# Pairs of probabilities, earlier value copies and a moved key tile in a hybrid decoder step

### What is the reference?

```python
def hybrid_layer(x, mem_k, mem_v, s_gla, s_hgrn, conv_buf, lb, p):
    h = rmsnorm(x, p['norm_mix_g'])
    z = h @ p['w_in']                      # queries, keys, values, gates
    ...
    o_mix = jax.nn.sigmoid(mix_a) * o_gla + jax.nn.sigmoid(mix_b) * o_hgrn
    x = x + (o_mix @ p['w_out']).astype(x.dtype)
    hx = rmsnorm(x, p['norm_xattn_g'])
    mq = (hx @ p['w_mem_q']).reshape(B, L, MEM_HEADS, MEM_DH)
    sc = jnp.einsum('blhd,bmhd->bhlm', mq, mem_k).astype(jnp.float32) * (MEM_DH ** -0.5)
    pr = jax.nn.softmax(sc, axis=-1).astype(mem_v.dtype)
    mo = jnp.einsum('bhlm,bmhd->blhd', pr, mem_v).reshape(B, L, D_MODEL)
    x = x + (mo @ p['w_mem_o']).astype(x.dtype)
    ...
    x = x + (act @ p['w_ffn_down']).astype(x.dtype)
```

### What was edited?

In the memory attention the transposed probabilities were written to PSUM and copied to SBUF head by head, 4 times; now two heads are transposed into one bank and copied together, 2 times, and the first pair is turned one step later. Value copies (`keep_values`) of groups 2 and later are put ahead of the split of their step on ScalarE. Memory key tile 9 is moved from in front of w_out to between its blocks 1 and 2. In group 6 (NG - 2) key tiles 2 and 3 of the next group come earlier against the values and block quarters; in the groups whose successor is HGRN the scores of the next group come one block quarter later; and `mem_roots` comes one list entry earlier against the scores' mark, which is itself one later.

```diff
--- before.py
+++ after.py
@@ -217,11 +217,16 @@
         else:
             between(2)
         mixer_value(g, 0)
-        some(1)
+        if g != NG - 2:
+            some(1)
         between(2 if g + 1 < NG else 3)
+        if g == NG - 2:
+            some(1)
+            between(3)
         mixer_value(g, 1)
         some(1)
-        between(3 if g + 1 < NG else 4)
+        if g != NG - 2:
+            between(3 if g + 1 < NG else 4)
         mixer_value(g, 2)
         some(1)
         if g + 1 < NG:
@@ -230,16 +235,17 @@
         if g + 1 < NG:
             some(1)
             mark("outputs", g)
-            some(2)
+            some(3)
             mark("scores", g + 1)
-            some(1)
     mark("outputs", NG - 1)
     mem_key(5)
     mark("sums", NG - 1)
-    for t in range(6, 10):
+    for t in range(6, 9):
         mem_key(t)
     for b in range(4):
         moving("w_out", b * CW, CW, BWO + b)
+        if b == 1:
+            mem_key(9)
     for t in range(10, 13):
         mem_key(t)
     moving("w_mem_q", 0, CW, BMQ)
@@ -411,8 +417,8 @@
     dve[e + 4].append(("mem_mean", 0))
     act[e + 4].append(("mem_root", 0))
     dve[e + 5].append(("mem_scale", 0))
-    pe[e + 8].append(("mem_roots", 0))
-    dve[e + 8].append(("mem_roots", 0))
+    pe[e + 7].append(("mem_roots", 0))
+    dve[e + 7].append(("mem_roots", 0))
     for t in range(KT):
         dve[TILE_AT[24 + t]].append(("mem_key", t))
     e = MARKS["sums", NG - 1]
@@ -452,8 +458,8 @@
     for b in range(2):
         for lst in (act, dve):
             lst[CACHED["ck", 0]].append(("softmax", b))
-        pe[CACHED["ck", 0] + 2].append(("turn_probs", b))
-        act[CACHED["ck", 0] + 2].append(("keep_probs", b))
+    pe[CACHED["ck", 0] + 3].append(("turn_probs", 0))
+    act[CACHED["ck", 0] + 3].append(("keep_probs", 0))
     norm(0, BLOCK_END[BWO + 3] + 1)
 
     for b in range(NUP):
@@ -467,7 +473,7 @@
 
 def comes_first(what, arg):
 
-    return what == "mixed_low" and arg[1] >= 2 or what == "keep_block" and BWO <= arg < BUP
+    return what == "mixed_low" and arg[1] >= 2 or what == "keep_block" and BWO <= arg < BUP or what == "keep_values" and arg >= 2
 
 
 def is_last_query(i):
@@ -866,7 +872,7 @@
             def mem_mixed(e):
 
                 if e < 2:
-                    pe.wait_ge(S("probs_kept"), MH)
+                    pe.wait_ge(S("probs_kept"), MH // 2)
                     pe.wait_ge(S("tokens_turned"), 8)
                 else:
                     pe.wait_ge(S("heads_low"), e - 1)
@@ -1102,8 +1108,7 @@
                 att_scores(2, at)
                 merge(BMO - 1)
                 att_scores(3, at)
-                turn_probs(2)
-                turn_probs(3)
+                turn_probs(1)
                 for e in range(4):
                     mem_mixed(e)
 
@@ -1128,14 +1133,16 @@
                     mm = pe.matmul(VB[1 + b // 2][:, c:c + NPR], Zm[:, d * P:(d + 1) * P], merge_m[:], start=True, stop=True)
                 mm.then_inc(S("rows_merged"), 1)
 
-            def turn_probs(b):
-                pe.wait_ge(S("probs_ready"), b + 1)
-                if b == 0:
+            def turn_probs(c):
+                if c == 0:
                     pe.wait_ge(S("sums_kept"), NG)
                 else:
-                    pe.wait_ge(S("probs_kept"), b)
-                for t in range(MT):
-                    mm = pe.transpose(VB[0][:, t * T:(t + 1) * T], pr[b % 2][:, t * P:(t + 1) * P], ident[0:T, 0:T])
+                    pe.wait_ge(S("probs_kept"), c)
+                for b in (2 * c, 2 * c + 1):
+                    pe.wait_ge(S("probs_ready"), b + 1)
+                    for t in range(MT):
+                        at = (b % 2 * MT + t) * T
+                        mm = pe.transpose(VB[0][:, at:at + T], pr[b % 2][:, t * P:(t + 1) * P], ident[0:T, 0:T])
                 mm.then_inc(S("probs_turned"), 1)
 
             def norm_sum(k):
@@ -1415,9 +1422,9 @@
                 act.wait_ge(S("max_ready"), b + 1)
                 act.activation(pr[b % 2][:], VB[1 + b % 2][0:T, 0:M], ACT.Exp, bias=small[0:T, 1:2], accum_out=small[0:T, 2:3]).then_inc(S("exp_done"), 1)
 
-            def keep_probs(b):
-                act.wait_ge(S("probs_turned"), b + 1)
-                copy(prT[:, :, b, :], cols3(VB[0][:, 0:MT * T], T)).then_inc(S("probs_kept"), 1)
+            def keep_probs(c):
+                act.wait_ge(S("probs_turned"), c + 1)
+                copy(prT[:, :, 2 * c:2 * c + 2, :], VB[0][:, 0:2 * MT * T].rearrange("p (h t n) -> p t h n", h=2, t=MT)).then_inc(S("probs_kept"), 1)
 
             def att_high(c):
                 act.wait_ge(S("rows_merged"), 2 * c + 2)
@@ -1429,10 +1436,9 @@
 
                 softmax(2)
                 mem_query(BMO - 1)
-                keep_probs(2)
                 split(i + LEAD)
                 softmax(3)
-                keep_probs(3)
+                keep_probs(1)
                 act.wait_ge(S("mem_out"), 16)
                 copy(mX0[:, :, :, 0:OWN], ownX[:, :, 0:OWN].bitcast(F32).rearrange("p (o t) n -> p o t n", o=1)
                      .to_broadcast([P, 2, KT, OWN])).then_inc(S("heads_owned"), 1)
@@ -1535,7 +1541,7 @@
             for i, st in enumerate(STEPS):
                 for what, arg in ACT_AT[i]:
                     if comes_first(what, arg):
-                        keep_block(arg)
+                        (keep_block if what == "keep_block" else keep_values)(arg)
                 if st["kind"] == "m" and st["block"] == BUP and st["q"] == 0:
                     for stage in (norm_squares, norm_root, norm_high):
                         stage(1)
```

### Where does the old version spend its time?

One profiled execution on the slowest core, in us unless ns is written; L12 is line 12 of the kernel. 1 busy time (PEld: TensorE's weight loads), 2 busy tenths in 40 slices (PEclk: granted clock), 3 DMA queues, 4 the chain that ended last, 5 costly groups with the idle time before them and its releaser, 6 DMA issues.

```text
span 1431.5 us, 16833 instructions; the slowest of 8 cores (1406.1 to 1431.5 us)
## 1 busy us (share of the span) xinstructions
PE 1272.5 (89%) x6798; PEld 932.6 (65%) x6798; DVE 1048.9 (73%) x1134; ACT 806.5 (56%) x826; POOL 24.0 (2%) x48
## 2 busy tenths in 40 slices
PE   6899999799999998979999898799598898887765
PEld 3576878577788697967998586566354455455332
DVE  4775885756667788878766775377679898888776
ACT  4554553664636565667445664366555656566665
POOL 2000000000000000000000000000000000000000
PEclk9999998976768898989989999999799989998999
DMA  9977665857667777687556987699999999999994
GB/s 297 319 223 225 249 221 199 264 190 251 197 216 249 249 244 263 230 280 265 209 188 207 358 277 266 243 296 329 347 336 343 347 339 345 336 342 330 345 340 182
DMA packets 56145, 391.43 MB, mean 273 GB/s; under 512 B 6592, under 2 KB 6766, under 8 KB 11100
## 3 DMA queue, kind: packets, MB, share of 16 engines
q1 hardware_dynamic: 52916, 377.36, 77.3%
q0 software_dynamic: 3152, 13.00, 2.7%
HBM read 385.46 MB, written 4.87 MB: 273 GB/s over the span
## 4 chain that ended last, share of the span: by engine, by line
PE 54%; DMA 19%; DVE 16%; ACT 7%; issue 4%; SPq 1%; DVEq 0%; ACTq 0%
DMA raw<-in_w_rest 14%; DVE wL L1577 11%; PE B L801 6%; PE B L798 6%; PE B L818 6%; PE B L819 6%; PE B L822 5%; ACT wH L1229 5%; DMA raw<-in_w_heads 5%; PE B L923 3%; PE B L945 3%; PE B L982 2%; PE B L1022 1%; PE B L1063 1%; PE B L840 1%
## 5 line engine op out<-in xcount | busy, mean ns | idle before, releaser
L1577 DVE TENSOR_TENSOR wL<-raw,wH 128x2048 fp32r<-128x2048 f32 (+1 forms) x340 | 766.0, 2277 | 185.8 <-ACT wH L1229 185.5
L1229 ACT ACTIVATE wH<-raw 128x2048 fp32r<-128x2048 f32 (+1 forms) x340 | 640.7, 1899 | 197.6 <-DMA raw<-in_w_rest 73.1
L798 PE MATMUL B<-wH,XA 128*84 128x512 f32 (+1 forms) x708 | 212.4, 425 | 19.8 <-ACT wH L1229 13.0
L801 PE MATMUL B<-wL,XA 128*84 128x512 f32 (+1 forms) x708 | 210.4, 422 | 20.4 <-DVE wL L1577 19.8
L801 PEld LDWEIGHTS B<-wL,XA 128*84 128x84 f32 x708 | 113.8, 165 | 93.1 <-DVE wL L1577 36.9
L798 PEld LDWEIGHTS B<-wH,XA 128*84 128x84 f32 x708 | 109.2, 164 | 77.4 <-issue 22.9
L818 PE MATMUL B<-hH,wH 128*128 128x264 f32 x384 | 103.1, 302 | 4.9 <-issue 4.9
L819 PE MATMUL B<-hL,wH 128*128 128x264 f32 x384 | 101.6, 299 | 0.0
L982 PEld LDWEIGHTS B<-stack,Z 84*128 84x128 f32 x444 | 63.9, 215 | 33.3 <-ACT Z L1229 17.2
L818 PEld LDWEIGHTS B<-hH,wH 128*128 128x128 f32 x384 | 79.1, 206 | 7.6 <-issue 6.6
L819 PEld LDWEIGHTS B<-hL,wH 128*128 128x128 f32 x384 | 78.9, 206 | 0.7
(11 more groups left out here) (297 smaller groups left out, 1558.8 us busy)
## 6 DMA issues: line engine op xcount, KB each, us to landing
raw<-in_w_rest SPq DMA_DIRECT2D x187, 1024.0 KB, 18.0
raw<-in_w_heads SPq DMA_DIRECT2D x160, 1024.0 KB, 6.9
raw<-in_w_rest SPq DMA_DIRECT2D x8, 768.0 KB, 20.5
xa<-in_xa SPq DMA_DIRECT2D x4, 528.0 KB, 11.1
gtok<-in_xtok POOLq DMA_DIRECT2D x1, 2048.0 KB, 14.0
s0g<-in_s_gla POOLq DMA_DIRECT2D x4, 512.0 KB, 5.6
out_gla_s<-s0g POOLq DMA_DIRECT2D x4, 512.0 KB, 3.8
mem<-in_mem POOLq DMA_DIRECT2D x1, 2048.0 KB, 16.0
```

The costliest lines, as they stand in the source:

```text
L798: pe.matmul(dst, X[:, q * QK + k, :], wh[:, k, :], start=(q == 0 and k == 0), stop=False)
L801: mm = pe.matmul(dst, X[:, q * QK + k, :], wl[:, k, :], start=False, stop=(st["last"] and k == QK - 1))
L1229: return act.activation(dst, src, ACT.Copy, scale=scale)
L1577: return dve.tensor_tensor(dst, x, y, op)
```

### How long did it take before?

| | |
|---|---|
| measured, median of 3 | 1422.46 us (1418.9 to 1432.0) |
| profiled execution | 1433.35 us |
| its span, slowest core (of 8: 1406.1 to 1431.5) | 1431.5 us |
| TensorE matmuls busy | 1272.5 us, 89% |
| VectorE busy | 1048.9 us, 73% |
| ScalarE busy | 806.5 us, 56% |
| moved by DMA | 391.43 MB, mean 273 GB/s |
| granted TensorE clock, mean of the slowest core | 0.91 |
| chain that ended last | PE 54%, DMA 19%, DVE 16%, ACT 7%, issue 4% |

### Faster or slower?

Run time went down by 0.92%.

The changed kernel takes 1409.6 us (median of 21 runs) against 1423.04 us for the kernel before (21 runs beside it): ratio 0.9908, 95% interval 0.9890 to 0.9926, 13.1 us less (here and below, the saving in us is worked out from the ratio). The forecast was 1407 us, range 1396 to 1419. Ratios and intervals leave out executions in which the cores of one die ran longer at a lower granted clock, while the medians in us are over all executions, so the two can differ a little. The profiled execution of the changed kernel took 1422.56 us, above its median; its slowest core is core 6.

A forecast was written before the change was run, and what follows sets the result against it. The prediction took TensorE to bound the kernel where the change acts, and transfers from about 925 us. Its terms summed to 20 us saved, less 4 to 5 us, giving 1407 us, range 1396 to 1419.

The forecast's parts named there:

- Tail: From about 925 us transfers bound the kernel; idle time removed ahead should bring the end forward by the same amount.
- Probabilities: Memory attention's softmax: turning in pairs removes TensorE's 5.1 us wait and about 4 of 6.1 us; 9 us in sum.
- Lower clock behind a gap: Matmuls after the first softmax gap ran at a lower granted clock; some 1.5 us saved.
- Key tile between w_out blocks: From 775 to 815 us, a tile of about 7.5 us TensorE work lets the transfers catch up: 5 us.
- Value copies: Waits for kept values, 11.5 us: copies ahead let outputs run, the next block waits for the same transfer: 3 us.
- Scores one step later: Moving the scores one step later saves 1.5 of 3.8 us of waiting.
- The 4 to 5 us taken off: Taken from the 20 us sum: granted clock may fall when TensorE idles less, and starved stretches may only move.
- The way to 1428 us: Strongest counter-case: lower clock in mixer groups and late splits starving TensorE after each value group eat the gains; 1428 us.

### Why was the prediction right?

The kernel became faster because short items of the memory attention's softmax no longer stand behind long weight splits on ScalarE and VectorE: TensorE's waits of 5.1 and 6.1 us there fell to 0 and 1.9 us, and the stretch that holds them from 48.6 to 37.0 us. The gain is this chain's: with the probabilities turned and kept in pairs, and nothing else changed, the kernel took 0.9914 (0.9895 to 0.9932) of the time before, with the whole change 0.9908 (0.9890 to 0.9926), and with everything but the pairs 0.9988 (0.9974 to 1.0002). The direction and the total were forecast right (1407 us, measured 1409.6), but half of the terms in the sum were not. The gain of 0.9% is also just below the 1% that the forecast gave 0.53 to pass; it lies in the class within 1%, which had 0.43.

- **Tail.** I said that idle time removed ahead of the transfer-bound tail brings the end forward by the same amount. Right: with the whole change the stretch from the first cached scores to the first mixed heads shrank from 48.6 to 37.0 us, and the stretches behind it kept their length (61.2, 325.4 and 119.4 us before; 61.5, 326.0 and 120.7 us after) at a DMA share of 0.99 to 1.00 on the way to w_ffn_down. The border was set too early, though: I let the transfers bound the kernel from about 925 us, but in the stretch of the memory values, to about 976 us before, TensorE was idle 0.4 us of 61 and the DMA share was 0.77. After the change that share is 0.87 at the same length, so this stretch had room for more transfers.
- **Probabilities.** Forecast 9 us, and 1.5 us for the clock; together 11.6 us in the traces, 12.3 us timed alone. Right in mechanism: TensorE waited 5.1 us for a 0.2 us copy that stood on ScalarE behind two splits of 1.9 us each, and 6.1 us for the last softmax, which stood on VectorE behind a split, which stood behind ScalarE's split, which stood behind a copy waiting for TensorE. With four copies kept and only their places moved, the kernel took 0.9923 (0.9899 to 0.9946), so it is mostly the order, not the count; the count is worth 1.9 us in the traces (39.0 against 37.1 us). Moving the first two heads alone left the second wait at 6.1 us and cut the stretch to 41.9 us: 6.7 us for the first gap (5.7 against a trace from the same chip) and 4.9 us for the second. This split rests on the traces; timed, that step measured 0.9973 (0.9943 to 1.0003).
- **Lower clock behind a gap.** Forecast 1.5 us. Behind the 5.1 us wait the matmuls of the next tile started 0.21 us apart for about 4 us and then 0.12 us apart, so that tile took 7.9 us (882.8 to 890.7) where it takes 5.8 us (48 matmuls at 0.12 us): 2.1 us. The stretch's granted clock was 0.89 before and 1.00 after. The Trainium skill, "TensorE: Matmul & The Clock Gate", section "What's actually happening", has two levels, 1.2 and 2.4 GHz; 256 columns at one per clock are 0.213 and 0.107 us at these levels, an estimate from that page. The trace's 0.21 us agrees with the first, its 0.12 us lies 0.01 us above the second.
- **Key tile between w_out blocks.** The step that was mis-sized: forecast 5 us, measured 2.4 us alone (0.9983, 0.9969 to 0.9997). The starved waits in w_out, in which TensorE waits for split weights, fell by 3 us, and w_out then had to wait about 1.7 us for the mixers' result, since one tile less stood ahead of it. I counted what the tile fills and not what it had covered in its old place. I had also taken a tile for 7.5 us of TensorE work, where its 48 matmuls take 5.8 us at the upper clock.
- **Value copies.** The step that failed: I said that the outputs would run in time in which TensorE had starved, for 3 us. Alone the copies measured 1.0007 (0.9981 to 1.0033). The wait for the values went from 7.7 to 0.7 us, and a wait of 7.7 us for the next group's scores took its place. Their exponentials stand on ScalarE behind the same split, which waits 5.45 us for its transfer, and VectorE's work on them, from 613.17 us, stands behind VectorE's next split, 6.9 us after the exponentials are done. The Trainium skill, "Perfetto Trace Analysis", section "Tensor Engine Instruction (MATMUL, LD_WEIGHTS)", says that ScalarE and VectorE execute strictly first in, first out. ScalarE's timeline agrees, with the exponentials at 604.54 right behind the split of 602.72.
- **Scores one step later.** Forecast 1.5 us of a wait of 3.8 us. That wait is 2.7 us after the change, on the slowest core of each trace. With the rest of the mixer order the step brought the last scores forward by 6 us in the traces, and all of it was lost before the last outputs: TensorE's idle time between the two rose from 3.1 to 7.6 us, with new waits of 4.9 us for the squares of the memory and 3.7 us for its root. The first has the cause that the change removed elsewhere: ScalarE is busy without a pause from 634.09 us and does three splits ahead of the squares at 645.68, for which TensorE waits until 646.77. The granted clock of this stretch fell too, from 0.98 to 1.00 down to 0.92 to 0.96: behind the 4.9 us wait 16 matmuls took 5.8 us, and the next 16 of the same kind 3.6 us. Everything but the pairs gave 1.7 us and the key tile alone 2.4 us, so the mixer groups' part is worth nothing that these runs can tell from zero. Whether those two waits alone took the gain back was not tried; the trace only shows them where it went.
- **The 4 to 5 us taken off.** I took them off because the clock might fall when TensorE idles less, and because starved stretches may only move. The first reason did not hold: the clock rose where TensorE's idle time fell (0.89 to 1.00 in the softmax stretch) and fell where the idle time grew (between the last scores and the last outputs). The way to 1428 us that I feared, a lower clock in the mixer groups, did not show either: on one chip, ahead of the last scores, it was 0.91 to 0.93 both with the mixer groups changed (38.8 us idle) and unchanged (45.1 us idle). The second reason held, and was larger than I allowed: of the 9.5 us forecast outside the softmax chain 1.7 us came (0.9988). This was partly covered by the amount taken off, and partly by the softmax chain giving 1 to 2 us more; that the total came so close is in part luck.

### What carries over to other kernels?

In these traces each of ScalarE and VectorE works through its list in order, so a 0.2 us copy cost 5 us when long, deferrable work stood ahead of it, and a copy that waited for TensorE cost 4 us more by what stood behind it. Ask of each short item on a serial chain what stands ahead of it and what it holds up; move it, and put ready long work of the waiting engine (here a tile with all its weights split) into the gap. But when the item ahead waits for a transfer, moving one consumer past it did nothing here, as the next consumer still stood behind it. Whether moving all of them, on both engines, helps was not tried. And the filler taken from one place opened a wait where it had stood (1.7 us of the 3 us won).

### What did the runs show that I had not expected?

- A gap costs more than itself: 5.1 us of waiting were followed by about 4 us of matmuls that started 0.21 us apart in place of 0.12 us, another 2.1 us. The same shows behind the new wait for the squares of the memory: 16 matmuls took 5.8 us in place of 3.6 us.
- While the softmax stretch grew shorter its transfers reached a DMA share of 1.00 (337 GB/s) from 0.80 (305 GB/s): the stretch had slack in the transfers before and has none now. TensorE's remaining idle time there, 2.8 us, is still waiting for the softmax, the queries' copy and the kept probabilities and not for weights; whether the transfers would limit a further gain was not tried.
- A wait can move on at its full size: 7.7 us at the outputs became 7.7 us at the scores, and the engine that ended it was no longer ScalarE but VectorE.
